# Gate tables of a two-layer encoder from two rounded products per token, with GpSimd splitting all fill slots

**Profiler page.** The page is one execution under the profiler, slowest core; times in us unless marked ns, Lnnn a source line. Parts: engine busy times, 40 slices in busy tenths (PEclk is TensorE's granted clock), DMA queues, the critical chain, the costliest instruction groups (busy, mean ns, idle before and its releaser), DMA issues.

```text
span 2363.4 us, 42813 instructions
## 1 busy us (share of the span) xinstructions
PE 2249.5 (95%) x14620; PEld 2045.0 (87%) x14620; DVE 1548.9 (66%) x2484; ACT 1198.3 (51%) x1956; POOL 262.2 (11%) x160
## 2 busy tenths in 40 slices
PE   6997989999999999999979989899999999999998
PEld 5896779999999998888868968799999999988887
DVE  4746665977777556666566467559777765566665
ACT  4565544467776433333345655444677754333332
POOL 2200002840000000000031100038300000000000
PEclk9998989999999999999989988899999999999999
DMA  5532344544444655555645314445444445555564
GB/s 189 206 136 81 116 134 143 178 152 139 137 142 143 193 182 193 193 192 191 204 149 199 129 66 134 137 139 181 149 138 138 142 152 186 188 186 194 195 194 144
DMA packets 102635, 377.30 MB, mean 160 GB/s; under 512 B 11392, under 2 KB 11392, under 8 KB 101760
## 3 DMA queue, kind: packets, MB, share of 16 engines
q1 hardware_dynamic: 101664, 371.24, 47.2%
q10 hardware_dynamic: 864, 4.77, 0.6%
HBM read 374.92 MB, written 1.05 MB: 159 GB/s over the span
## 4 chain that ended last, share of the span: by engine, by line
PE 82%; DVE 12%; issue 3%; ACT 3%; DMA 0%; POOL 0%; DVEq 0%; SPq 0%; ACTq 0%; POOLq 0%
PE ps L491 25%; PE ps L492 24%; PE ps L493 24%; PE ps L735 5%; PE ps L500 2%; DVE arena L1368 1%; DVE arena L1371 1%; DVE arena L1362 1%; DVE w_lo L1124 1%; DVE arena L1413 1%; DVE ps L1409 1%; DVE arena L1374 1%; DVE arena L1365 1%; DVE arena L1417 1%; DVE ps L1374 1%
## 5 line engine op out<-in xcount | busy, mean ns | idle before, releaser
L491 PE MATMUL ps<-hT_hi,w_hi 128*128 128x256 f32 x2688 | 781.5, 291 | 13.3 <-DVE hT_lo L1142 6.5
L986 ACT ACTIVATE w_hi<-raw 128x1024 fp32r<-128x1024 f32 x512 | 520.9, 1053 | 514.0 <-PE ps L493 511.9
L492 PE MATMUL ps<-hT_lo,w_hi 128*128 128x256 f32 x2688 | 767.2, 285 | 0.0
L493 PE MATMUL ps<-hT_hi,w_lo 128*128 128x256 f32 x2688 | 766.7, 285 | 0.0
L1446 DVE TENSOR_TENSOR w_lo<-raw,w_hi 128x1024 fp32r<-128x1024 f32 x436 | 518.8, 1220 | 108.7 <-ACT w_hi L986 108.7
L491 PEld LDWEIGHTS ps<-hT_hi,w_hi 128*128 128x128 f32 x2688 | 523.0, 195 | 17.8 <-issue 14.5
L492 PEld LDWEIGHTS ps<-hT_lo,w_hi 128*128 128x128 f32 x2688 | 523.3, 195 | 0.9
L493 PEld LDWEIGHTS ps<-hT_hi,w_lo 128*128 128x128 f32 x2688 | 522.1, 194 | 0.0
L491 PE MATMUL ps<-w_hi,wgt_hi 128*128 128x512 f32 x1024 | 398.9, 390 | 0.5 <-DVE wgt_lo L1503 0.5
L492 PE MATMUL ps<-w_lo,wgt_hi 128*128 128x512 f32 x1024 | 398.7, 389 | 0.0
L493 PE MATMUL ps<-w_hi,wgt_lo 128*128 128x512 f32 x1024 | 398.4, 389 | 0.0
(11 more groups left out here) (167 smaller groups left out, 2342.9 us busy)
## 6 DMA issues: line engine op xcount, KB each, us to landing
raw<-in_w_u SPq DMA_DIRECT2D x256, 512.0 KB, 3.3
raw<-in_w_v SPq DMA_DIRECT2D x256, 512.0 KB, 4.0
raw<-in_stream SPq DMA_DIRECT2D x192, 512.0 KB, 3.4
arena<-in_bias ACTq DMA_DIRECT2D x2, 1024.0 KB, 7.9
arena<-in_subk ACTq DMA_DIRECT2D x2, 1024.0 KB, 6.8
x<-in_x SPq DMA_DIRECT2D x1, 1024.0 KB, 4.9
out<-x SPq DMA_DIRECT2D x1, 1024.0 KB, 3.9
arena<-in_params ACTq DMA_DIRECT2D x2, 281.5 KB, 6.0
```

The costliest lines, as they stand in the source:

```text
L491: mm(out_, left[0], right[0], start=start, stop=False, skip_group_check=group)
L492: mm(out_, left[0], right[1], start=False, stop=False, skip_group_check=group)
L493: return mm(out_, left[1], right[0], start=False, stop=stop, skip_group_check=group)
L986: f(w_hi[:, slot, :], raw[:, slot, :], ACT.Copy).then_inc(hi_ready.sem, 1)
```

**Old kernel.**

| what | value |
|---|---|
| median of 3 runs | 2365.54 us (2363.98 to 2366.05) |
| the profiled execution's own time | 2365.12 us |
| its span in the profile | 2363.4 us |
| busy, TensorE products | 2249.5 us (95%) |
| busy, VectorE | 1548.9 us (66%) |
| busy, ScalarE | 1198.3 us (51%) |
| busy, GpSimd | 262.2 us (11%) |
| chain of waits that ended last | PE 82%, DVE 12%, issue 3%, ACT 3% |
| `gate_group` products (L735) | 1024 records, 137.2 us |
| `make_hot` (L1452), 128x1024 | 128 times, mean 1219 ns |
| `split_e` on VectorE in PEER (L1446), 128x1024 | 436 times, mean 1220 ns |
| `weigh_hot` (L1049), 128x128 | 512 times, mean 391 ns |

**Task.**

```python
# per token t: 8 heads x 16 chosen experts, each expert = 128 * i + j
g = jax.nn.softmax(best_s, axis=-1)
hid = jax.nn.gelu(jnp.einsum('td,thkd->thk', xb, u[eb]), approximate=False)
out = jnp.einsum('thk,thkd->td', (gb * hid).astype(vb.dtype), v[eb])
```

**Change tried.** Each gate product becomes two rounded (`fp32r`) products that add up in the accumulator: the weight is split in a rounded high part (`route_w[:, 0]`, written by ScalarE) and the rest (`route_w[:, 1]`, written by VectorE). `hot` becomes a rounded tensor; ScalarE scales its rows by the high part as before, and VectorE writes a second set of rows, `hot_lo`, scaled by the low part. The `w_lo` of all 64 fill slots moves from VectorE to GpSimd, and the counters of the slots follow.

```diff
-N_POOL = N_EARLY + 2
+N_POOL = N_EARLY + 2 * FILL
@@ GpSimd
-                with pool.Fori(0, N_EARLY // SLOTS) as r:
+                with pool.Fori(0, N_POOL // SLOTS) as r:
...
-                for e in range(2):
-                    pool.wait_ge(hi_ready.sem, hi_ready.at(layer, N_STREAM + N_EARLY + e + 1))
...
@@ TensorE, gate_group and fill_slot
-                        last = mm(ps[:, k, q * P:(q + 1) * P], hot[k][:, 0, q, :], hot[k][:, 1, q, :],
-                                  start=True, stop=True)
+                        mm(ps[:, k, q * P:(q + 1) * P], hot[k][:, 0, q, :], hot[k][:, 1, q, :],
+                           start=True, stop=False)
+                        last = mm(ps[:, k, q * P:(q + 1) * P], hot_lo[:, k, q, :], hot[k][:, 1, q, :],
+                                  start=False, stop=True)
...
-                    if first:
-                        pe.wait_ge(early_ready.sem, early_ready.at(layer, N_EARLY + e + 1))
-                    else:
-                        pe.wait_ge(w_ready.sem, w_ready.at(layer, u * 2 + (N_FILL + e + 1)))
+                    pe.wait_ge(early_ready.sem, early_ready.at(layer, u * 2 + (N_EARLY + e + 1)))
@@ ScalarE
-                    f(route[:, :, t * P:(t + 1) * P], ps[:, t, 0:3 * P].rearrange("p (a b) -> p a b", a=3),
-                      ACT.Copy).then_inc(route_ready.sem, 1)
+                    f(route[:, :, t * P:(t + 1) * P], ps[:, t, 0:2 * P].rearrange("p (a b) -> p a b", a=2), ACT.Copy)
+                    f(route_w[:, 0, t * P:(t + 1) * P], ps[:, t, 2 * P:3 * P], ACT.Copy).then_inc(route_ready.sem, 1)
...
-                        last = f(row, row, ACT.Copy, scale=route[:, 2, 4 * n + q:4 * n + q + 1])
+                        last = f(row, row.bitcast(F), ACT.Copy, scale=route_w[:, 0, 4 * n + q:4 * n + q + 1].bitcast(F))
@@ VectorE, make_hot
-                                    ALU.is_equal).then_inc(hot_ready.sem, 1)
+                                    ALU.is_equal).then_inc(dve_chain, 1)
+                    own.n += 1
+                    dve.wait_ge(dve_chain, own.n)
+                    v.tensor_tensor(hot_lo[:, n % 2], hot[n % 2][:, 0].bitcast(F),
+                                    route_w[:, 1, tokens].bitcast(F).unsqueeze(2).broadcast_to([P, 4, KEYS]),
+                                    ALU.mult).then_inc(hot_ready.sem, 1)
@@ VectorE, ahead of the fill stage
-                split_e(N_FILL + 2, 2)
-                dve.wait_ge(route_ready.sem, route_ready.at(layer, 2))
-                dve.sem_inc(seen_dve, 1)
+                for t in range(TT):
+                    dve.wait_ge(route_ready.sem, route_ready.at(layer, t + 1))
+                    own.one(v.tensor_tensor(route_w[:, 1, t * P:(t + 1) * P], ps[:, t, 2 * P:3 * P],
+                                            route_w[:, 0, t * P:(t + 1) * P].bitcast(F), ALU.subtract).then_inc(dve_chain, 1))
+                dve.wait_ge(dve_chain, own.n)
@@ VectorE, the fill loop
-                    split_e(N_FILL + 2 * u + 3, (2 * u + 3) % SLOTS)
+                    if last_pair:
+                        split_e(N_LATE + 1, 1)
...
-                    if not last_pair:
-                        split_e(N_FILL + 2 * u + 4, (2 * u + 4) % SLOTS)
+                    if u == FILL - 2:
+                        split_e(N_LATE, 0)
```

More of the change, by code:

```diff
@@ L43 @@
 N_LAYER = N_STREAM + 4 * PAIRS
-N_POOL = N_EARLY + 2
+N_POOL = N_EARLY + 2 * FILL
 N_DVE = N_LAYER - N_POOL
-N_FILL = N_STREAM - 2
-N_LATE = N_FILL + 2 * FILL
+N_LATE = N_STREAM
 N_V = N_LATE + 4 * LATE
@@ L129, in build @@
         hT_lo = sb("hT_lo", [P, KC, T], FR)
-        hot = overlay(("hot_0", [P, 2, 4, KEYS], F), ("hot_1", [P, 2, 4, KEYS], F))
+        hot = overlay(("hot_0", [P, 2, 4, KEYS], FR), ("hot_1", [P, 2, 4, KEYS], FR))
         wgt_hi, wgt_lo = overlay(("wgt_hi", [P, 2, 512], FR), ("wgt_lo", [P, 2, 512], FR))
         sb("hot_or_wgt", [P, 2 * 2 * 4 * KEYS])
+        hot_lo = sb("hot_lo", [P, 2, 4, KEYS], FR)
         x = sb("x", [P, TT, D])
-        route, = overlay(("route", [P, 3, T], F))
+        route, route_w = overlay(("route", [P, 2, T], F), ("route_w", [P, 2, T], FR))
         act_h = sb("act_h", [P, 2, 512])
@@ L364, in _ @@
                 for n in range(2 * FILL):
-                    if n < SLOTS + 2:
-                        load_u(fill_key(n // 2) + n % 2, N_EARLY + n + 1 - SLOTS, n % SLOTS, early_ready)
-                    else:
-                        load_u(fill_key(n // 2) + n % 2, N_FILL + n + 1 - SLOTS, n % SLOTS)
+                    load_u(fill_key(n // 2) + n % 2, N_EARLY + n + 1 - SLOTS, n % SLOTS, early_ready)
                 for i in range(SLOTS):
-                    load_u(i, N_LATE + i + 1 - SLOTS, i)
+                    load_u(i, N_POOL + i + 1 - SLOTS, i, early_ready)
                 for e in range(2):
@@ L471, in _ @@
                                                 ).then_inc(early_ready.sem, 1)
-                for e in range(2):
-                    pool.wait_ge(hi_ready.sem, hi_ready.at(layer, N_STREAM + N_EARLY + e + 1))
-                    pool.sem_inc(seen_pool, 1)
-                    nc.gpsimd.tensor_tensor(w_lo[:, e, :], raw[:, e, :], w_hi[:, e, :].bitcast(F), ALU.subtract
-                                            ).then_inc(early_ready.sem, 1)
                 pool.wait_ge(pool_chain, own.n)
@@ L734, in gate_group, with fill_slot @@
                     for q in range(4):
-                        last = mm(ps[:, k, q * P:(q + 1) * P], hot[k][:, 0, q, :], hot[k][:, 1, q, :],
-                                  start=True, stop=True)
+                        mm(ps[:, k, q * P:(q + 1) * P], hot[k][:, 0, q, :], hot[k][:, 1, q, :],
+                           start=True, stop=False)
+                        last = mm(ps[:, k, q * P:(q + 1) * P], hot_lo[:, k, q, :], hot[k][:, 1, q, :],
+                                  start=False, stop=True)
                     last.then_inc(g_mm.sem, 1)
-                def fill_slot(u, k, e, first=False):
-                    if first:
-                        pe.wait_ge(early_ready.sem, early_ready.at(layer, N_EARLY + e + 1))
-                    else:
-                        pe.wait_ge(w_ready.sem, w_ready.at(layer, u * 2 + (N_FILL + e + 1)))
+                def fill_slot(u, k, e):
+                    pe.wait_ge(early_ready.sem, early_ready.at(layer, u * 2 + (N_EARLY + e + 1)))
                     for kc in range(KC):
@@ L758, in _ @@
                 pe.wait_ge(early_gelu.sem, early_gelu.at(layer, EARLY - 1))
-                fill_slot(0, 0, 0, first=True)
+                fill_slot(0, 0, 0)
                 route_transposes(1)
                 gate_group(0, 0)
-                fill_slot(0, 0, 1, first=True)
+                fill_slot(0, 0, 1)
                 gate_group(1, 1)
```

**After the run.** Slower: a run takes 3.9% more time than it did.

The changed kernel takes 2458.07 us (median of 4 runs, 2441.15 to 2466.35), the kernel before 2364.76 us: a ratio of 1.039, 95% interval 1.033 to 1.046. The time is 93 us longer.

A forecast was written before the change was run, and what follows sets the result against it. TensorE was taken to bound the fill stage. From 2365.5 us, 43 us were taken off for shorter gate groups and 3 added for small operations at the stage's start: about 2325 us, range 2306 to 2385 us.

The forecast's parts named there:

- the price of a narrow rounded product: Fill-stage gate group: a rounded product of 128 columns takes about 0.065 us, eight 0.52 to 0.64 us, saving 33 to 49 us.
- the engines that were to follow undisturbed: Fill stage: VectorE, GpSimd (2.41 us a slot) and ScalarE (2.87 us of work) should follow a step of 3.4 us.
- TensorE bounds the stage: Fill stage: TensorE is busy 238 of 240 us in one layer; a step takes 3.76 us, 0.90 of them the gate group.
- The weight load need not stop it: Gate products: three loads within 0.31 us, at a length of 0.18 us, mean a distance of about 0.07 us.
- the nearest limit: Fill stage: ScalarE's 2.87 us of work is 85% of a 3.4 us step; the chain from one-hot to weighted rows ends there.
- The way to the other side: Gate group: narrow rounded products at native 0.225 us add 0.90 us a step, about 2480 us; chance of slower overall 0.28.
- The aside that 0.11 us a product would change nothing: Gate group: were each narrow rounded product to take 0.11 us, as one native record does, the time would not change.

**Why the prediction was wrong.**

The main cause of the 93 us: in the fill stage GpSimd's split of a slot (the subtraction that writes `w_lo`) and the VectorE operations that read two operands from SBUF shut each other out. Where two splits came back to back (5.7 us), `make_hot` took 2.53 instead of 1.22 us and `hot_lo` 2.77 instead of 0.69. VectorE's work for two steps then came to 9.3 us with its wait for ScalarE, against 7.5 us of work for TensorE. With one input of each of the two operations moved to PSUM, nothing else of the work being moved, the kernel took 2364.98 us, as long as before the change (ratio 1.0007, 0.9998 to 1.0017). With the splits back on VectorE it took 2365.93. So two steps of the prediction failed: the price of a narrow rounded product, which took the gain away, and the engines that were to follow undisturbed, which made the loss.

The Trainium skill has this rule: the page "SBUF — State Buffer", section "SBUF: two separate sides", says that a VectorE operation with two SBUF inputs and a GpSimd operation that reads SBUF take one port pair by an exclusive lock, and the one that comes second waits for the whole instruction. The trace agrees in both directions: with the splits on GpSimd and the products native, a `make_hot` that started 0.09 us after a split of 2.40 us took 3.40 us, and a split that started inside a `make_hot` took 3.01 us.

Point by point:

- *TensorE bounds the stage, with 3.76 us a step, 0.90 of them the gate group.* Right for the kernel before. With the second product of each token left out and one input of VectorE's two operations in PSUM, the step fell to 3.32 us and the time to 2311.88 us, in one run.
- *A rounded product of 128 columns takes about 0.065 us, from the line through 256 and 512 columns, so the group falls to 0.52 to 0.64 us and 33 to 49 us are saved.* This step failed. The product takes 0.11 us, and eight of them 0.89 us: no gain. Its price goes with the weight load: halving the moving columns left 0.11 us, halving the stationary columns gave 0.06. The page "TensorE: Matmul & The Clock Gate" of the Trainium skill, section "LDWEIGHTS (loading the stationary operand)", gives a load's time as its columns divided by 1.2, in ns; an estimate by this rule is 107 ns for 128 columns and 53 ns for 64. The distances between products in the traces, 0.11 and 0.06 us, agree within 0.01 us.
- *The weight load need not stop it, since three loads lay about 0.07 us apart.* This, the reason why the low price could stand, failed with it. It took one load to last 0.18 us, which is the mean over all transposes; the three loads in question last 0.14 us each. The first, at 502.82 us, came when the engine started again after a wait of 1.16 us, and the second followed it by 0.06 us; but the third lies 0.11 us behind the second, and the load after it, at 503.10, another 0.11 us. So the loads that the step rested on already showed the 0.11 us; why the first distance is shorter was not tried. Native gate products, whose eight records came every 0.11 us, would have been the nearer row.
- *The other engines follow a step of 3.4 us: VectorE loses 1.22 us and gains half, GpSimd needs 2.41 us.* This step made a miss of a gain into a loss. The lengths were each engine's alone, and were added as if the engines could not touch each other: beside a split `make_hot` took up to 2.84 us and `hot_lo` up to 2.78. ScalarE, named as the nearest limit, was not the one that was hit. The trace before had a sign: just ahead of the fill stage, a 128x128 operation of VectorE with two SBUF inputs took 0.97 us beside a GpSimd split that ended at 502.62, and 0.29 us 1.6 us later, with GpSimd idle.
- *The way to the other side: a narrow rounded product at the native rate of 0.225 us, about 2480 us.* The time came near the measured 2458 us, but by another mechanism. The aside that 0.11 us a product would change nothing was right for TensorE: with one input of VectorE's two operations in PSUM, products at 0.11 us gave 2364.98 us.

Rows of the kernel before for the third and the fourth point: the second and the third of the three weight loads; then VectorE and GpSimd ahead of the fill stage.

```profile
502.88 0.14 PEld L500 LDWEIGHTS ps<-ident,arena 128*128 128x128 f32 x1
...
502.99 0.14 PEld L500 LDWEIGHTS ps<-ident,arena 128*128 128x128 f32 x1
```

```profile
501.79 0.97 DVE L1430 TENSOR_TENSOR arena<-arena,ginv 128x128 f32<-128x128 f32 x1
...
503.43 0.29 DVE L1430 TENSOR_TENSOR arena<-arena,ginv 128x128 f32<-128x128 f32 x1
```

```profile
497.87 4.75 POOL L476 TENSOR_TENSOR w_lo<-raw,w_hi 128x1024 fp32r<-128x1024 f32 x2 [0.98 <-ACT w_hi L986]
```

**What to carry to other kernels.**

Before moving work from VectorE to GpSimd, list the VectorE operations that will run beside it and where their inputs lie: here, one input in PSUM brought 2458 us back to 2365. And price a narrow product by the larger of its weight load and its moving columns: in these traces a product came 0.11 us after the one before it with 64 and 128 moving columns, 0.119 with 256 and 0.23 with 512. A line through the wide products says nothing about where the load takes over.

**What the runs showed of the hardware.**

A native product of 128x128 and two rounded ones cost the same, 0.225 and 0.22 us: the native one also shows two records, each with a load of 128 columns.

TensorE of the kernel after waited 1.70 us for weighted rows, up to 704.27 us, and soon after that the granted clock fell for a while. In these rows the last three columns are the clock and the share and rate of the transfers:

```profile
687.77:697.09 9.32, 7.82 (x67) 7.62 (x66) 8.30 (x8) 5.39 (x16) 5.77 (x3) 1.00 0.31 113
706.40:715.69 9.29, 9.29 (x69) 9.11 (x68) 8.30 (x8) 5.37 (x16) 5.73 (x3) 0.85 0.35 113
705.80:709.00 3.20, 3.20 (x17) 3.20 (x17) 3.02 (x3) 2.40 (x7) 3.19 (x2) 0.50 0.00 0
```

From about 705.8 to 709.0 us the clock was 0.50, the lower level (1.2 GHz); a weight load then took 0.33 us instead of 0.19, and products of 256 columns came every 0.21 us instead of 0.12. It did not add to the loss: the first two rows each run from one `keep` to the `keep` two steps later, and two steps took 9.29 us with such a fall and 9.32 us at the full clock. Over the fill stage of the first layer the clock was 0.95, where the kernel before had 0.99 between 508 and 748 us.
